# Rotary key first among the latents, and the order of scan and roundings in the recurrent loop

**Profiler page.** One profiled execution on the slowest core, in us unless ns is written; L12 is line 12 of the kernel. 1 busy time (PEld: TensorE's weight loads), 2 busy tenths in 40 slices (PEclk: granted clock), 3 DMA queues, 4 the chain that ended last, 5 costly groups with the idle time before them and its releaser, 6 DMA issues.

```text
span 2465.7 us, 27233 instructions
## 1 busy us (share of the span) xinstructions
PE 2350.7 (95%) x10316; PEld 1854.8 (75%) x10316; DVE 1327.5 (54%) x2108; ACT 1049.3 (43%) x1684; POOL 605.5 (25%) x336
## 2 busy tenths in 40 slices
PE   6899998999999999997889999999999999999999
PEld 4567886878888887675677888887666677888887
DVE  5667376244444434557747545446477746444455
ACT  4444277333323344445445423235455545323234
POOL 3332355640000055332222000004544440000022
PEclk9899999999999999998999999999999999999999
DMA  4111222333233332111012333332211112333232
GB/s 147 35 37 52 84 86 77 111 103 103 94 90 111 95 102 77 43 57 33 18 54 77 103 94 107 94 102 78 85 52 59 57 57 86 102 94 99 90 102 69
DMA packets 56721, 198.29 MB, mean 80 GB/s; under 512 B 6416, under 2 KB 6928, under 8 KB 56592
## 3 DMA queue, kind: packets, MB, share of 16 engines
q1 hardware_dynamic: 55296, 194.28, 25.3%
q10 hardware_dynamic: 1296, 2.27, 0.3%
HBM read 194.43 MB, written 2.10 MB: 80 GB/s over the span
## 4 chain that ended last, share of the span: by engine, by line
PE 72%; DVE 15%; ACT 7%; issue 3%; POOL 2%; ACTq 0%; DVEq 0%; POOLq 0%
PE bank L1259 23%; PE bank L1261 23%; PE bank L1260 23%; DVE stats_sb L1788 2%; PE bank L1265 1%; DVE pt_lo L1609 1%; DVE t_tiles L1797 1%; ACT w_hi L1404 1%; ACT pt_hi L1429 1%; ACT t_tiles L1454 1%; POOL w_lo L1923 1%; POOL m_tiles L1959 1%; DVE w_hi L1588 1%; DVE t_tiles L1668 1%; ACT qk_hi L1429 1%
## 5 line engine op out<-in xcount | busy, mean ns | idle before, releaser
L1259 PE MATMUL bank<-a_hi,w_hi 128*128 128x512 f32 x1512 | 615.3, 407 | 33.9 <-POOL a_lo L1946 13.9
L1260 PE MATMUL bank<-a_lo,w_hi 128*128 128x512 f32 x1512 | 595.3, 394 | 0.0
L1261 PE MATMUL bank<-a_hi,w_lo 128*128 128x512 f32 x1512 | 594.5, 393 | 0.0
L1259 PE MATMUL bank<-h_hi,w_hi 128*128 128x512 f32 x1296 | 516.1, 398 | 6.9 <-DVE h_lo L1853 3.5
L1261 PE MATMUL bank<-h_hi,w_lo 128*128 128x512 f32 x1296 | 505.1, 390 | 0.0
L1260 PE MATMUL bank<-h_lo,w_hi 128*128 128x512 f32 x1296 | 505.0, 390 | 0.0
L1923 POOL TENSOR_TENSOR w_lo<-w_raw,w_hi 128x1024 fp32r<-128x1024 f32 x157 | 376.9, 2404 | 496.0 <-ACT w_hi L1404 446.4
L1404 ACT ACTIVATE w_hi<-w_raw 128x1024 fp32r<-128x1024 f32 x335 | 351.4, 1051 | 314.6 <-PE bank L1261 303.1
L1578 DVE TENSOR_TENSOR w_lo<-w_raw,w_hi 128x1024 fp32r<-128x1024 f32 x202 | 251.2, 1245 | 235.1 <-ACT w_hi L1404 233.2
L1259 PEld LDWEIGHTS bank<-a_hi,w_hi 128*128 128x128 f32 x1512 | 287.5, 190 | 110.2 <-issue 43.3
L1261 PEld LDWEIGHTS bank<-a_hi,w_lo 128*128 128x128 f32 x1512 | 287.5, 190 | 61.6
(11 more groups left out here) (293 smaller groups left out, 2678.6 us busy)
## 6 DMA issues: line engine op xcount, KB each, us to landing
w_raw<-in_weights SPq DMA_DIRECT2D x359, 512.0 KB, 3.5
x_resid<-in_x ACTq DMA_DIRECT2D x8, 256.0 KB, 9.2
out<-x_resid SPq DMA_DIRECT2D x8, 256.0 KB, 2.0
m_tiles<-in_p SPq DMA_DIRECT2D x6, 256.0 KB, 3.7
mats<-in_mats SPq DMA_DIRECT2D x1, 320.0 KB, 8.1
cos_sb<-in_rope SPq DMA_DIRECT2D x1, 256.0 KB, 8.8
sin_sb<-in_rope SPq DMA_DIRECT2D x1, 256.0 KB, 9.6
t_tiles<-in_positions SPq DMA_DIRECT2D x1, 256.0 KB, 3.8
```

The source lines that it names most:

```text
L1259: pe.matmul(out, w_parts[0], x_parts[0], start=start, stop=False)
L1260: pe.matmul(out, w_parts[0], x_parts[1], start=False, stop=False)
L1261: return pe.matmul(out, w_parts[1], x_parts[0], start=False, stop=stop)
```

**Starting point.**

| what | value |
|---|---|
| time, median of 3 runs (lowest to highest) | 2463.88 us (2463.44 to 2466.66) |
| profiled execution, its own time | 2467.0 us |
| profiled execution, span | 2465.7 us |
| PE (TensorE matmul) busy | 2350.7 us, 95% |
| DVE (VectorE) busy | 1327.5 us, 54% |
| ACT (ScalarE) busy | 1049.3 us, 43% |
| POOL (GpSimd) busy | 605.5 us, 25% |
| mean granted TensorE clock | 0.987 |
| span in the chain that ended last: PE, DVE, ACT, issue, POOL | 72%, 15%, 7%, 3%, 2% |

**Task.**

```python
# first block: recurrence over time, per channel
r, i = sigmoid(xc @ w_rg + b_rg), sigmoid(xc @ w_ig + b_ig)   # xc: causal convolution of x_rnn
log_a = -LRU_C * r * softplus(-lam)
a, b = exp(log_a), sqrt(-expm1(2.0 * log_a)) * (i * xc)
h[t] = a[t] * h[t - 1] + b[t]
y_a = (h * gelu(g_rnn)) @ w_rnn_proj

# second block: latent attention beside the dilated mixture
cq = rms_norm(h[..., o3:o4], q_norm, RMS_EPS)          # 384 columns: 3 tiles of 128
qb = (cq @ w_q_up).reshape(B, S, B_HEADS, B_NOPE + B_ROPE)
ckv = rms_norm(h[..., o4:o5], kv_norm, RMS_EPS)        # 256 columns: 2 tiles
kv = (ckv @ w_kv_up).reshape(B, S, B_HEADS, B_NOPE + B_V)
k_pe = apply_rope(h[..., o5:].reshape(B, S, 1, B_ROPE), cos_b, sin_b, B_ROPE)
kb = concatenate([kv[..., :B_NOPE], broadcast_to(k_pe, ...)], axis=-1)
```

**Change tried.** In the recurrent loop the scan moves from ahead of the roundings into their place behind the convolved tile's split, and the rounding of the scan's output moves behind the exponential that makes the decay. The switch that gives the rounding of weight chunks from VectorE back to ScalarE moves behind the last five gate products of that stage. In the second block the rotary key is computed as the first latent tile and rotated while the others are multiplied; the root of the query norm and its product with the rotary tables move into the same stretch, and the splits and the key gains change order. The weave's step counts of the latent heads go from 11 to 7 (15 to 9 for the first), and the value products of the last two mixture heads are interleaved with the next head's transposes one slot later, where before they followed their own transposes.

```diff
--- before.py
+++ after.py
@@ -572,16 +572,16 @@
         if n >= 1:
             gl_in(n - 1, bank_g)
         branch_x(n)
-        if n >= 2:
-            scan(n - 2)
 
         def roundings(n=n):
             split_x(n)
             if n >= 2:
-                split_hr(n - 2)
+                scan(n - 2)
 
         if n >= 1:
             gates(n - 1, roundings)
+            if n >= 2:
+                split_hr(n - 2)
             decay_root(n - 1)
         else:
             roundings()
@@ -602,9 +602,9 @@
     gate_a(4)
     scan(KT - 1)
     split_hr(KT - 1)
-    p.add("round_by", arg="act")
     for n in (6, 1, 3, 5, 7):
         gate_a(n)
+    p.add("round_by", arg="act")
     p.outputs([("w_rnn_proj", "w_rnn_proj", n) for n in range(KT)], "hr", ALL_K, h, merge,
               lambda n: (("merged", n),), together=0)
     norm_tile, norm_square, norm_finish = rms_norm("mlp", h, lambda k: ("x", "mix", k), (("tile", "w_up", 31),),
@@ -688,7 +688,7 @@
     run(project_p(0, 0, KT))
     p.flush()
     p.add("load_mask", before=p.take(("xr", 0)))
-    embed(0, "ple", h, "ab", a, (("tile", "ab_latent", 5),), True)
+    embed(0, "ple", h, "ab", a, (("tile", "ab_latent", QL + KVL - 1),), True)
     p.add("logs")
 
 
@@ -794,39 +794,50 @@
         sq = mom.square(m[i], (("latent", i),), ("lat_sq", [m[6]]))
         p.add("gain_latent", i, n=i, buf=m[i], before=(("latent", i), sq), arg=at)
 
+    kpe = QL + KVL
+
     def latents():
-        for i in range(QL + KVL + 1):
+
+        def root():
+            q_mom.root(p.bank(0, 2, ("rstd", "q_lat")), 1.0 / Q_LORA, RMS_EPS, frees=(("q_up_in", 7),), over=B_DIM, step=m[6])
+
+        for i in (kpe, *range(kpe)):
             got = p.bank(0, 2, ("latent", i))
             yield from p.products([("ab_latent", "ab_latent", i, got)], "ab", ALL_K, a)
             p.add("latent", i, n=i, bank=got[0], buf=m[i], before=p.take(m[i]))
             p.free[m[i]] = (("hi", "lat", i), ("lo", "lat", i))
             if i < QL:
                 gain_latent(q_mom, i, ("q_norm", i))
+            if i == 0:
+                p.later(2, lambda: p.add("rotate_kpe", buf=m[kpe], tmp=m[6], before=(("latent", kpe),),
+                                         before_tmp=p.take(m[6], ("kpe_rot",))))
+            if i == QL - 1:
+                p.later(2, root)
+            if i == QL:
+                p.later(2, lambda: p.add("root_table", before=(("rstd", "q_lat"), ("kpe_rot",))))
             yield
 
     lat_free = lambda i: (("tile", "ab_q_up", 7),) if i < QL else (("tile", "ab_kv_up", 7),)
 
+    def split_latent(i):
+        p.split("lat", i, a[i], m[i], (("gain_latent", i),), lat_free(i), lo="pool" if i % 2 else "dve")
+
     def first_latent():
 
 
-        kpe = QL + KVL
-        for i in range(QL, QL + KVL):
+        for i in range(QL):
+            split_latent(i)
+        yield
+        for i in range(QL, kpe):
             gain_latent(kv_mom, i, ("kv_norm", i - QL))
-        for i in range(QL):
-            p.split("lat", i, a[i], m[i], (("gain_latent", i),), lat_free(i), lo="pool" if i % 2 else "dve")
         yield
-        q_mom.root(p.bank(0, 2, ("rstd", "q_lat")), 1.0 / Q_LORA, RMS_EPS, frees=(("q_up_in", 7),), over=B_DIM, step=m[6])
-        yield
-        p.add("rotate_kpe", buf=m[kpe], tmp=m[6], before=(("latent", kpe),), before_tmp=p.take(m[6], ("kpe_rot",)))
-        for i in range(QL, QL + KVL):
-            p.split("lat", i, a[i], m[i], (("gain_latent", i),), lat_free(i), lo="pool" if i % 2 else "dve")
-        p.split("lat", kpe, a[kpe], m[kpe], (("kpe_rot",),), (("kpe_copied", 1, 1),), lo="dve", rows=slice(B_NOPE, B_DIM))
-        p.free[m[kpe]] = (("hi", "lat", kpe), ("lo", "lat", kpe))
-        yield
-        p.add("root_table", before=(("rstd", "q_lat"), ("kpe_rot",)))
+        for i in range(QL, kpe):
+            split_latent(i)
         head = qkv_latent(0)
         yield from some_of(head, QL)
         kv_mom.root(p.bank(0, 2, ("rstd", "kv_lat")), 1.0 / KV_LORA, RMS_EPS, frees=(("kv_up_in", 7),), step=m[6])
+        p.split("lat", kpe, a[kpe], m[kpe], (("kpe_rot",),), (("kpe_copied", 1, 1),), lo="dve", rows=slice(B_NOPE, B_DIM))
+        p.free[m[kpe]] = (("hi", "lat", kpe), ("lo", "lat", kpe))
         yield from head
 
     def qkv_latent(hh):
@@ -876,9 +887,9 @@
             p.add("logs")
             part, steps = latents(), latent_steps
         elif slot < n_a + 1 + B_HEADS:
-            part, steps = qkv_latent(slot - n_a - 1), 2 * head_steps + 1
+            part, steps = qkv_latent(slot - n_a - 1), head_steps + 2
             if slot == n_a + 1:
-                part, steps = first_latent(), 2 * head_steps + 5
+                part, steps = first_latent(), head_steps + 4
         elif slot == n_a + 1 + B_HEADS:
             p.flush()
             load_p(1, m[0:2])
@@ -893,11 +904,11 @@
             part, steps = some_of(steps_2, (KT - 3) * ahead_2), (KT - 3) * ahead_2
         soft, turns, vals = slot - 2, slot - 3, slot - 4
         softmax = None if not 0 <= soft < n_ab else mixture_softmax(soft) if soft < n_a else latent_softmax(soft - n_a)
-        if 0 <= turns < n_a:
+        if 0 <= turns < n_a - 2:
             values = chained(mixture_turns(turns), mixture_values(turns))
         else:
-            values = in_turn(mixture_values(vals) if n_a <= vals < n_ab else None, mixture_turns(turns) if 0 <= turns < n_ab else None)
-        weave((part, steps), (softmax, 4), (values, 8, 0.3 if turns == 0 else 0.12 if turns < n_a else 0.05))
+            values = in_turn(mixture_values(vals) if n_a - 2 <= vals < n_ab else None, mixture_turns(turns) if 0 <= turns < n_ab else None)
+        weave((part, steps), (softmax, 4), (values, 8, 0.3 if turns in (0, n_a - 2) else 0.12 if turns < n_a else 0.05))
 
         def values_of(i):
             return (("pv", i, 3),)
```

**Estimate beforehand.** PE, busy for 95% of the span, was taken as the bound, with DVE the limit at the latents; only idle time and lowered clock could be won back. 5 us from the recurrent stage plus 10 at the latents gave 2449 us, range 2438 to 2461.

**Outcome.** The edit hardly moved the run time (+0.44%).

The changed kernel takes 2477.41 us (median of 5; before 2465.13 in the same comparison): 1.0044 of before, with a 95% interval of 1.0028 to 1.006. It is slower by about 11 us. A second comparison gave 1.0043 (1.003 to 1.0055), from medians of 2478.38 and 2467.11 us. One execution, the first, took 8224.73 us: its 128x512 matmuls took about 1.1 us each, though its records show the full granted clock, and why is not known; it is left out of the ratios, and the trace shown here is of another execution of the same kernel, with a span of 2478.1 us.

What follows compares the result with a forecast made beforehand.

Steps and rivals of the forecast that it cites:

- 5 us from the recurrent loop: Recurrent loop and its tail: most of PE's two waits of 3.6 us go, and perhaps 2 us of weight-chunk waits.
- 10 from the latents: At the latents: PE's waits of 1120 to 1162 us shrink by 7 us, a fuller clock gives some 3 more.
- the new spacing of the later heads: Later heads: counted as nothing, since it spreads their products but brings their splits closer to the scores that need them.
- The rival that the prediction named: Eight latent heads: PE waits over 2 us each, clock falls further in 1160 to 1200 us; 2470 us, slower-outcome chance 0.06.
- rotation, root and tables under the latent products: At the latents: moved from DVE's row to where PE is full and DVE half idle; 10 us with the clock.
- The term that was mis-sized: At the latents: PE's waits of 1120 to 1162 us should shrink by 7 us.
- the last table product, 2.72 us: At the latents: stands in DVE's row ahead of a low part that holds PE for 6.09 us.
- The low part of the convolved tile: Recurrent loop: comes about 1 us earlier, as scan and product no longer precede it but its high part still does.
- The tanh of the decay: Recurrent loop: comes about 0.5 us earlier, since the decay's exponential no longer waits for the scan.
- giving chunk roundings to DVE: Tail of the recurrent stage: PE waits 5.6 us for chunks ACT rounds; DVE has room, winning perhaps 2 us.

**Why the prediction was wrong.**

The prediction said 2449 us, about 15 us faster: 5 us from the recurrent loop and 10 from the latents. The kernel became 11 us slower.

**The main cause: the step counts of the latent heads.** The prediction counted the new spacing of the later heads as nothing. That step failed, and it decides the sign. A step count tells the function that interleaves the streams of a slot how densely to lay one of them, and it went from 11 to 7 for a stream of six steps. With 11 the last step, the split of key and query, is laid at half of the slot; with 7 it is laid at 0.79 of it, so that a head's key and query are rounded right ahead of the scores that read them. The chain behind the key's bank (DVE takes it out, ACT makes the high part, GpSimd the low parts) takes 4.0 us, and PE ran out of other work beside it. With the counts alone changed, the kernel took 2483.67 us, 1.007 of before (1.0053 to 1.0088), and PE waited 17.4 us for GpSimd's low parts where the kernel before waits 3.3. With only the counts put back in the changed kernel it took 2468.4 us, 1.0009 of before (0.9999 to 1.0018) where the whole change has 1.0043, some 8 us less, and that wait was gone, where the whole change has 17.6 us of it.

The 17.6 us are not the loss itself: with the counts put back, PE's waits for DVE's low part of the softmax's output rose from 9.8 to 21.3 us. The stretch of the mixture and latent heads is what counts: 337.3 us with the whole change, 328.1 with the counts put back, 330.1 before and 344.8 with the counts alone.

**The rival that the prediction named was the true one in kind.** It said that later splits and shifted value products could make PE wait over 2 us in each latent head while the clock falls, and end at 2470 us. The waits came out at 1.6 to 3.8 us in seven heads, one in each, and the time at 2477 us. The clock fell elsewhere than forecast: from 1120 to 1160 us it was 0.74 where it had been 0.83, and from 1160 to 1200 us 0.89 where it had been 0.91. The rival got a chance of 0.06, although the kernel before already had this wait twice, 2.4 us at the longest: a sign that the old spacing was barely early enough.

**The clock takes a share beside the waits.** The table has PE's waits from 1080 to 1345 us; over the four windows from 1120 to 1280 us, 40 us times one minus the granted clock, summed, which bounds from above what the clock took; and the length of the mixture and latent heads' stretch. All are in us.

| kernel | PE's waits | clock, at most | stretch |
|---|---|---|---|
| before | 32.8 | 18.8 | 330.1 |
| the recurrent part alone | 29.8 | 18.8 | 328.1 |
| the latents' order alone | 29.1 | 13.6 | 323.7 |
| the counts alone | 41.5 | 30.8 | 344.8 |
| the whole change | 35.1 | 22.4 | 337.3 |
| the same, value products back | 36.3 | 17.6 | 334.7 |
| the same, counts put back | 32.2 | 15.6 | 328.1 |

From the counts put back to the whole change, the waits grow by 2.9 us and the clock's share by up to 6.8, and the stretch by 9.2, so the clock takes more than the waits' sum. But half of the clock's growth is one piece: in the trace of the whole change the granted clock stands at the lower of its two levels, 1.2 GHz, for 20.5 us (1133.4 to 1153.9), and with the counts put back for 13.7 us at this place. The longer piece begins beside two waits for DVE, of 3.84 us up to 1131.91 and of 2.08 us up to 1134.64. And with the value products put back PE waits 16.8 us for GpSimd in six heads and as long in all, but the clock's share is 17.6 us. So that many short waits by themselves lower the clock is not shown. The Trainium skill, "TensorE: Matmul & The Clock Gate", section "What's actually happening", says that the clock is set by how busy the engine has been recently; the drop behind the two waits agrees.

**The latents: right in kind, too large.** The prediction gave 10 us to rotation, root and tables under the latent products. With that order alone the kernel took 2464.35 us, 0.9988 of before (0.9976 to 0.9999), and the stretch of the mixture and latent heads was 6.4 us shorter (323.7 where it was 330.1). The term that was mis-sized is PE's waits: up to the first latent head's scores they fell from 11.6 to 6.7 us, by 4.9 where 7 were forecast, and from 1080 to 1345 us by 3.7 (32.8 to 29.1). The wait of 6.09 us for a low part did go, but PE then waits 3.64 us, where it had waited 1.97, for DVE to empty the first query's bank. The prediction had also put the last table product, 2.72 us, ahead of that low part. Its own rows say otherwise: the wait had ended at 1131.61 us, and the product starts at 1132.30. Nor were the 2.72 us work of DVE: 0.69 us is what the product takes once it is moved, and the last section shows why. Of the 6.4 us only about 3 show in the whole time; in that kernel's trace the stretch behind the latent heads, with unchanged code, took 1113.2 us where it had taken 1108.8.

**The recurrent loop: nothing where 5 us were forecast.** With that part alone the kernel took 1.001 of before (0.9998 to 1.0021), and the loop 149.6 us instead of 148.6. The low part of the convolved tile came 1.07 us earlier, as forecast (400.94, where it was 402.01), but the loop's period did not shrink: the convolution's first product starts every 14.2 us, 353.03 to 367.20 before and 352.05 to 366.26 after. The failed step is that the prediction took PE's wait to be set by the place of one instruction. PE's share of a period, 54 matmuls that start 0.227 us apart, is 12.3 us, so what PE waits is the period of DVE and ACT less 12.3, wherever in the round it waits. One round became longer, from 15.01 to 15.80 us (366.26 to 382.06), and that is most of the loop's 1.0 us. In it the moved scan meets GpSimd, which makes the low part of a weight chunk from 370.87 to 373.26 us. DVE's scan in that round before, and after:

```profile
370.97 1.22 DVE L1752 TENSOR_TENSOR_SCAN sin_sb<-t_tiles 128x512 f32<-128x512 f32 x1
...
371.54 2.81 DVE L1763 TENSOR_TENSOR_SCAN sin_sb<-t_tiles 128x512 f32<-128x512 f32 x1
```

That scan takes 2.81 us in all four traces with the changed loop and 1.22 in all three without. The tanh of the decay did come earlier, and DVE's square behind it starts 0.57 us earlier, but the square itself took back 0.50 of them. In DVE's timeline this is the square before:

```profile
405.51 0.69 DVE L1745 TENSOR_TENSOR t_tiles<-t_tiles 128x512 f32<-128x512 f32 x1 [2.22 <-ACT cos_sb L1486]
```

and after, with GpSimd's low part of the scan's output, which the change moved beside it:

```profile
404.94 1.19 DVE L1756 TENSOR_TENSOR t_tiles<-t_tiles 128x512 f32<-128x512 f32 x1 [0.86 <-ACT cos_sb L1497]
...
404.29 1.29 POOL L1957 TENSOR_TENSOR h_lo<-t_tiles,h_hi 128x512 fp32r<-128x512 f32 x1 [4.43 <-ACT h_hi L1440]
```

It ends at 406.13, before at 406.20. Behind the last round, giving chunk roundings to DVE won nothing either: from the last convolution's first product to the last gate product it is 53.7 us before and 53.8 after. The chunk's low part still waits its turn on GpSimd, behind the low part of the scan's output, and PE's next gate product starts 0.10 us behind the chunk's low part in both (417.82 and 417.71). GpSimd's timeline before:

```profile
414.12 1.29 POOL L1946 TENSOR_TENSOR h_lo<-t_tiles,h_hi 128x512 fp32r<-128x512 f32 x1 [2.79 <-ACT h_hi L1429]
415.37 2.35 POOL L1923 TENSOR_TENSOR w_lo<-w_raw,w_hi 128x1024 fp32r<-128x1024 f32 x1
```

and after:

```profile
414.01 1.29 POOL L1957 TENSOR_TENSOR h_lo<-t_tiles,h_hi 128x512 fp32r<-128x512 f32 x1 [2.79 <-ACT h_hi L1440]
415.26 2.35 POOL L1934 TENSOR_TENSOR w_lo<-w_raw,w_hi 128x1024 fp32r<-128x1024 f32 x1
```

PE's waits for weight chunks were 5.6 us and are 5.9, where 2 us less were forecast.

**The shifted value products** cost, beside the new counts, 6.7 us by the medians of ten executions each: with them alone put back, 2471.68 us against 2478.38. Where they cost it is not shown: the two traces differ by 2.6 us in the attention stretch, hardly more than the 2.0 us by which two traces of the same code differ there, and by 4.5 us behind it. How much they cost beside the old counts was not run by itself. With the counts put back the attention stretch is 4.4 us longer than with the latents' order alone (328.1 against 323.7), but those two kernels also differ in the recurrent part, so nothing more can be said.

**What stays open.** The stretch behind the latent heads, where no code differs, took 1108.8 us in the traces of the kernel before and of the kernel with the value products put back, and 1111.6 to 1113.3 in the other five. Those 2.8 to 4.5 us come and go with pieces of lowered clock: 3.4 us of the stretch are at the lower level in the trace before, and 13.7 us in that of the whole change. Whether an earlier part of the kernel sets them off or chance does, single traces can't tell; they are part of the 12.4 us between the two spans, of which the changed code explains 8.2.

**What to carry to other kernels.**

A number that sets where work is laid in a slot is a change of its own, even if it looks like bookkeeping beside the real edit: follow the chain from the producer to its next reader, and see how many microseconds of other work lie beside it. Spacing a stream's steps evenly can cost when its last step feeds what comes next. In a loop where two engines hand work to and fro, shorten the round, not the wait: here an instruction put earlier only moved the place where the matmul engine waits. Before a long instruction is counted as work saved, compare it with others of the same shape, and look at what GpSimd does at that moment. And see in the rows that the instruction really ends ahead of the wait that is put down to it.

**What the runs showed of the hardware.**

A product of two tensors that both lie in the on-chip memory SBUF takes DVE 0.69 us (128 or 32 partitions, 512 elements), but 1.19 us at 404.94 in the loop after, where GpSimd works from 404.29 to 405.58, and 2.72 us for the last table product before. That one starts at 1132.30, and GpSimd's timeline in that trace has:

```profile
1131.89 2.58 POOL L1923 TENSOR_TENSOR w_lo<-w_raw,w_hi 128x1024 fp32r<-128x1024 f32 x1 [3.05 <-ACT w_hi L1404]
```

GpSimd ends at 1134.47 and DVE 0.55 us later, at 1135.02; in the other case 0.55 us later too (405.58 and 406.13). So DVE seems to stand until GpSimd is done and then to do nearly its whole work. In the trace before, a scan that starts at 430.24 while GpSimd works from 430.16 to 432.54 takes 3.38 us instead of 1.22. The Trainium skill, "SBUF — State Buffer", section "Terms", says that the port pair that DVE and GpSimd share is held for the full instruction and that the loser fully blocks; these three cases agree, and so does the moved scan of the loop (371.54 to 374.35, with GpSimd at work until 373.26).

The traces also show a limit. Products of the same 128x512 shape that read one operand from a bank, where matmuls leave their results, are not held up: 21 of them lie wholly inside an instruction of GpSimd in the trace before and take 0.68 to 0.69 us, like the rest. So it is the products and scans with both operands in SBUF whose place matters: the same table product, moved to 1113.01 us, took 0.69.
